# Turning the values of a two-way scan to rows in the feature stage instead of in the scan

### Which function is being tuned?

```python
def wkv7_scan(r, w, k, v, a, b, reverse):
    ...
    def step(S, inp):
        r_t, w_t, k_t, v_t, a_t, b_t = inp
        Sa = jnp.einsum('bhij,bhj->bhi', S, a_t)
        S = S * w_t[:, :, None, :] + Sa[..., None] * b_t[:, :, None, :] + v_t[..., None] * k_t[:, :, None, :]
        y = jnp.einsum('bhij,bhj->bhi', S, r_t)
        return S, y
    ...
    for d, (xw, xa, rev) in enumerate(((xw_f, xa_f, False), (xw_b, xa_b, True))):
        ...
        ys.append(wkv7_scan(hd(r), hd(decay), hd(kd), hd(v), -kk, kk * hd(iclr), rev))
    y = ys[0] + ys[1]
```

### What does the change do?

The values are turned in the feature stage: behind ten of its items, one for each 128 tokens, TensorE transposes the four tiles of values, and ScalarE copies them out of PSUM, in an order with the first heads of all four tiles ahead of the second heads, and stores them in a new DRAM tensor `vtok`. The scan loads each direction's values from it in four transfers of 64 rows, each row a run of 1 KB, straight into `tokv`, behind the last product of the step before. The turning of values, the copy behind it and the buffer `vb` are gone from the scan; the turning of `kt` moves up into the slots behind levels 1 and 2. The bulk store leaves the values out. In the last stage two semaphores are replaced by two older ones that count on.

```diff
+    vtok = nc.dram_tensor("vtok", (NT, RW), F32).ap()
...
-                pool.dma_start(feat[0:3 * RT].rearrange("t p n -> p t n"), zt[:, 0:3 * RT, :]).then_inc(z_stored, 16)
+                pool.dma_start(feat[0:2 * RT].rearrange("t p n -> p t n"), zt[:, 0:2 * RT, :]).then_inc(z_stored, 16)
...
+        V_AFTER = {2 * t + 3: t for t in range(NTT)}
...
+                    if n in V_AFTER:
+                        t = V_AFTER[n]
+                        if t >= 2:
+                            pe.wait_ge(vt_read, t - 1)
+                        for vf in range(RT):
+                            ins = pe.transpose(bank(3 + 4 * (t % 2))[:, vf * P:(vf + 1) * P],
+                                               zt[:, 2 * RT + vf, t * P:(t + 1) * P], ident[:, :])
+                        ins.then_inc(vt_psum, 1)
...
+                    if n in V_AFTER:
+                        t = V_AFTER[n]
+                        act.wait_ge(vt_psum, t + 1)
+                        if t >= 2:
+                            act.wait_ge(vt_stored[t % 2], 16 * (t // 2))
+                        act.copy(turned_v[:, t % 2].rearrange("p (h f k) -> p f h k", h=2, k=C),
+                                 bank(3 + 4 * (t % 2)).rearrange("p (f h k) -> p f h k", h=2, k=C))
+                        act.drain().then_inc(vt_read, 1)
+                        act.dma_start(vtok[t * P:(t + 1) * P, :], turned_v[:, t % 2]).then_inc(vt_stored[t % 2], 16)
+                for b in range(2):
+                    act.wait_ge(vt_stored[b], 16 * (NTT // 2))
...
-        NTOK = 3
+        NTOK = 2
...
-        TOKENS = {0: ((0, 0), (1, 0)), 1: ((0, 1),), 2: ((1, 1),), 3: ((0, 2),), 4: ((1, 2),)}
+        TOKENS = {0: ((0, 0), (1, 0)), 1: ((0, 1),), 2: ((1, 1),)}
...
-                            sp.wait_ge(tok_psum[d], NTOK * (g - 1) + 2)
-                        sp.dma_start(flat(vb[d]).rearrange("p (a b) -> p a b", b=2 * C),
-                                     feat[F_V:F_V + RT, :, first:first + 2 * C].rearrange("t p n -> p t n")
-                                     ).then_inc(vb_in[d], 16)
+                            sp.wait_ge(y_psum[d], 2 * g)
+                        for h in range(2):
+                            for c in range(2):
+                                sp.dma_start(flat(tokv[d][h * C:(h + 1) * C, c * RT:(c + 1) * RT]),
+                                             vtok[first + c * C:first + (c + 1) * C, h * RT * C:(h + 1) * RT * C]
+                                             ).then_inc(tokv_in[d], 16)
...
-                        if q == 1:
-                            pe.wait_ge(vb_in[dt], 16 * g + 16)
-                        x = (bt, vb, kt)[q][dt]
+                        x = (bt, kt)[q][dt]
...
                                 pe.wait_ge(tok_read[d], NTOK * (g + 1))
+                                pe.wait_ge(tokv_in[d], 64 * g + 64)
...
-                                ins = heads(at_bank(d, 3, f), km[d][:, i, 0], tokv[d][:, i], start=False)
+                                ins = heads(at_bank(d, 3, f), km[d][:, i, 0],
+                                            tokv[d][:, RT * place(d, c) + f], start=False)
...
-                        act.copy(flat((tokb, tokv, tokk)[q][dt]), bank(4 * dt + 1)).then_inc(tok_read[dt], 1)
+                        act.copy(flat((tokb, tokk)[q][dt]), bank(4 * dt + 1)).then_inc(tok_read[dt], 1)
```

More of the change, by code:

```diff
@@ L417, in build @@
         act_small = sem("act_small")
+        turned_v = at(E_ + 2 * KD * P, 2, RW)
+        vt_psum = sem("vt_psum")
+        vt_read = sem("vt_read")
+        vt_stored = [sem(f"vt_stored{b}") for b in range(2)]
+        V_AFTER = {2 * t + 3: t for t in range(NTT)}
         lam_dot = sem("lam_dot")
@@ L751, in build @@
         o2 += 2 * W
-        vb = [at(o2 + d * W, NI, C) for d in range(2)]
-        o2 += 2 * W
         bm = [at(o2 + d * 2 * W, NI, 2, C) for d in range(2)]
@@ L783, in build @@
         cin_free = [sem(f"cin_free{d}") for d in range(2)]
-        vb_in = [sem(f"vb_in{d}") for d in range(2)]
+        tokv_in = [sem(f"tokv_in{d}") for d in range(2)]
         zeroed = sem("zeroed")
@@ L946, in step @@
                                 i = 2 * f + place(d, c)
+                                j = RT * place(d, c) + f
                                 heads(at_bank(d, 1, f), state[d][:, f], ar[d][par][:, i, 1], stop=False)
-                                heads(at_bank(d, 1, f), tokv[d][:, i], km[d][:, i, 1], start=False, stop=False)
+                                heads(at_bank(d, 1, f), tokv[d][:, j], km[d][:, i, 1], start=False, stop=False)
                                 if f == 0:
@@ L952, in step @@
                                 heads(at_bank(d, 2, f), tokb[d][:, i], gu[d][:, f], stop=False)
-                                ins = heads(at_bank(d, 2, f), tokk[d][:, i], tokv[d][:, i], start=False)
+                                ins = heads(at_bank(d, 2, f), tokk[d][:, i], tokv[d][:, j], start=False)
                             ins.then_inc(y_psum[d], 1)
@@ L1834, in build @@
               (x6_in[1], 16 * (NTT // 2)), (xf_in, 0)]
-        rmsf = sem("rmsf")
-        yf_ready = sem("yf_ready")
         out_stored = sem("out_stored")
@@ L1847, in _ @@
                 for t in range(NTT):
-                    sp.wait_ge(yf_ready, t + 1)
+                    sp.wait_ge(h6_ready, NTT + t + 1)
                     sp.dma_start(out[t * P:(t + 1) * P, :], xf[:, t]).then_inc(out_stored, 16)
@@ L1858, in _ @@
                     act.activation(small[:, 16 + t:17 + t], small[:, t:t + 1], ACT.Sqrt,
-                                   bias=cst[:, 0:1], scale=1.0 / D).then_inc(rmsf, 1)
+                                   bias=cst[:, 0:1], scale=1.0 / D).then_inc(rms6_ready, 1)
             @block.vector
@@ L1864, in _ @@
                 for t in range(NTT):
-                    v.wait_ge(rmsf, t + 1)
+                    v.wait_ge(rms6_ready, NTT + t + 1)
                     v.reciprocal(small[:, 32 + t:33 + t], small[:, 16 + t:17 + t])
@@ L1868, in _ @@
                     v.scalar_tensor_tensor(xf[:, t], xf[:, t], small[:, 32 + t:33 + t], gf,
-                                           ALU.mult, ALU.mult).then_inc(yf_ready, 1)
+                                           ALU.mult, ALU.mult).then_inc(h6_ready, 1)
 def masks():
```

### Where does the old version spend its time?

One profiled execution on the slowest core, in us unless ns is written; L12 is line 12 of the kernel. 1 busy time (PEld: TensorE's weight loads), 2 busy tenths in 40 slices (PEclk: granted clock), 3 DMA queues, 4 the chain that ended last, 5 costly groups with the idle time before them and its releaser, 6 DMA issues. The chain is left out here.

```text
span 2839.6 us, 83889 instructions
## 1 busy us (share of the span) xinstructions
PE 2592.3 (91%) x36096; PEld 2048.7 (72%) x36096; DVE 1980.0 (70%) x3190; ACT 1397.2 (49%) x2105; POOL 302.9 (11%) x251
## 2 busy tenths in 40 slices
PE   5999987996999999969919999999999999999993
PEld 3455543664999999955518888888888888888882
DVE  4244137886777677651179888888988888889872
ACT  3211145776222232221126767666676676666662
POOL 0000000001321312212100110100011100000100
PEclk9999998998999899989959999999999999999997
DMA  3112216001323213044329999999999999999974
GB/s 120 48 37 96 94 71 250 1 1 45 85 56 85 56 48 85 12 159 170 111 97 349 319 332 326 327 320 320 344 322 325 328 326 325 316 332 336 320 252 165
DMA packets 283470, 547.40 MB, mean 193 GB/s; under 512 B 13376, under 2 KB 97088, under 8 KB 283168
## 3 DMA queue, kind: packets, MB, share of 16 engines
q1 hardware_dynamic: 274320, 508.63, 51.2%
q0 software_dynamic: 8848, 34.08, 4.6%
HBM read 490.24 MB, written 52.43 MB: 191 GB/s over the span
## 5 line engine op out<-in xcount | busy, mean ns | idle before, releaser
L1734 DVE SCALAR_TENSOR_TENSOR arena<-arena 128x1024 f16<-128x1024 f32 x768 | 898.4, 1220 | 49.6 <-ACT arena L1679 42.8
L1631 PE MATMUL ps<-arena 128*128 128x160 f16 x12288 | 857.4, 233 | 7.3 <-DVE arena L1769 4.2
L1631 PEld LDWEIGHTS ps<-arena 128*128 128x128 f16 x12288 | 853.8, 98 | 11.0 <-DVE arena L1769 4.6
L1679 ACT ACTIVATE arena<-arena 128x1024 f16<-128x1024 f32 x768 | 760.2, 1050 | 90.8 <-PE ps L1659 90.4
L878 PE MATMUL ps<-arena 64*64 64x32 f32 (+2 forms) x11520 | 434.0, 227 | 31.6 <-DVEq L1039 21.6
L878 PEld LDWEIGHTS ps<-arena 64*64 64x64 f32 x11520 | 416.1, 138 | 36.3 <-DVEq L1039 21.8
L1649 PE MATMUL ps<-arena 128*128 128x512 f16 x1536 | 342.6, 379 | 0.0
L387 PE MATMUL ps<-arena 128*128 128x512 f16 (+1 forms) x1584 | 285.7, 344 | 0.7 <-ACT arena L236 0.7
L1649 PEld LDWEIGHTS ps<-arena 128*128 128x128 f16 x1536 | 145.1, 98 | 176.9 <-DVE arena L1734 6.3
L387 PEld LDWEIGHTS ps<-arena 128*128 128x128 f16 x1584 | 154.9, 98 | 131.7 <-ACT arena L236 1.2
L1700 ACT ACTIVATE arena<-ps 128x160 f32<-128x160 f32 x256 | 77.8, 304 | 258.0 <-PE ps L1631 257.8
(11 more groups left out here) (227 smaller groups left out, 2792.8 us busy)
## 6 DMA issues: line engine op xcount, KB each, us to landing
arena<-w_gate SPq DMA_DIRECT2D x128, 1024.0 KB, 6.8
arena<-w_up SPq DMA_DIRECT2D x128, 1024.0 KB, 6.9
arena<-w_down SPq DMA_DIRECT2D x128, 1024.0 KB, 6.9
arena<-feat SPq DMA_DIRECT2D x120, 256.0 KB, 4.7
feat<-arena SPq DMA_DIRECT2D x20, 640.0 KB, 3.0
arena<-w_in SPq DMA_DIRECT2D x21, 512.0 KB, 4.0
arena<-tokens SPq DMA_DIRECT2D x20, 512.0 KB, 4.0
feat<-arena POOLq DMA_DIRECT2D x1, 7680.0 KB, 22.8
```

What stands on the lines that cost most here:

```text
L1631: ins = pe.matmul(ps[:, o:o + SLOTS], part(4 * c + 2 * w + k // 4, pw) [:, k % 4, f * P:(f + 1) * P], xT2[:, px, k], start=(k == 0 and i = ...
L1679: act.activation(split[k % SPLIT][:, q * PW:(q + 1) * PW], ring[k % RING][:, q * PW:(q + 1) * PW], ACT.Copy, scale=W_SCALE).then_inc(w_hi, 1)
L1734: v.scalar_tensor_tensor(split[k % SPLIT][:, WCH + q * PW:WCH + (q + 1) * PW], ring[k % RING][:, q * PW:(q + 1) * PW], W_SCALE, split[k % ...
```

### How fast was the old version?

| | us |
|---|---|
| profiled execution, its own time | 2841.82 |
| its span | 2839.6 |
| TensorE matmul busy | 2592.3 (91%) |
| VectorE busy | 1980.0 (70%) |
| ScalarE busy | 1397.2 (49%) |
| feature stage, first to last store issued | about 405 to 470 |
| scan, first load issued to last turning set | 691 to 1203 |

### What did the forecast say?

It took TensorE, busy almost throughout the scan, to set the pace together with VectorE's transposes. About 4 us added in the feature stage minus 6 us saved in the scan gave about 2 us less: 2844 us, range 2834 to 2856.

### Did it help?

The edit cost 1.9% of the run time.

The changed kernel takes 2902.0 us (median of 4 runs, 2876.8 to 2915.8), beside 2850.1 us for the kernel before (4 runs): ratio of the two 1.0188, 95% interval 1.0133 to 1.0243. It is slower by about 52 us.

A forecast was written before the change was run, and what follows sets the result against it.

The forecast's parts named there:

- The turning that is taken out: Scan: two of six turning sets leave each step, 20 sets of 1.16 us, about 23 us of TensorE work.
- hidden behind VectorE's chain: Scan, levels 3 and 4: the next products also await VectorE's transpose, so 0.3 us per slot, about 6 us for 20.
- The feature stage: Feature stage: forty added turns take about 8.5 us; three of TensorE's waits for VectorE hide some, leaving about 4 us.
- The loads of the values: Scan: the 1 KB loads land long before they are needed; no cost counted.
- The sum: Whole kernel: 4 us added in the feature stage minus 6 us saved in the scan, about 2 us less.
- the low stretch behind the pauses of the first levels: Scan, first levels: granted clock averages 0.68; a set takes 2.02 us instead of 1.16, a level's products 4.62 instead of 3.90.
- the way to the other side: Scan: new pauses at levels 3 and 4 bring another low-clock stretch, 1.4 us per step, about 2858 us; slower chance 0.12.
- the side case: Scan: a low-clock stretch once more in each step, 1.4 us each, kernel about 2858 us; slower by over 0.5% given 0.12.

### Why was the prediction wrong?

It forecast 2844 us and no measurable change; the kernel took 2902.0 us, slower by 1.9%. The main cause is TensorE's granted clock in the scan: it fell from 0.96 to 0.82 of 2.4 GHz because the change left two slots of each scan step empty (a slot is the place between two levels of the inversion where TensorE turns a set of operands). Filling only those slots again with products that nobody reads brought the kernel to 2850.3 us, within 0.5% of the kernel before, which took 2844.6 us beside it; emptying only those slots in the kernel before made it slower by 1.3%, at a clock of 0.85 in the scan.

- The turning that is taken out is worth about 23 us of TensorE work. Right: the scan's length times its clock went from 490 to 469 us.
- Most of that was reckoned to be hidden behind VectorE's chain, so that a slot gives back 0.3 us. Right in kind: at the one level compared at full clock, it took 4.46 us with an empty slot in place of 4.67, so 0.21 us, which would be some 4 us for all twenty slots.
- The feature stage was to cost 4 us more. A little too much: it grew by 1.4 us. Four transposes took 0.60 us where 0.85 us was reckoned, and most of them fitted the time in which TensorE had waited for VectorE.
- The loads of the values were to land long before they are needed. Right: no wait of TensorE in the scan ends on a transfer. VectorE's wait for the other inputs at the start of the scan went from 9.4 to 11.1 us.
- The sum took the clock for given. This is the step that failed. The prediction had seen the low stretch behind the pauses of the first levels and named its return as the way to the other side, but gave 12 in 100 to any slowdown beyond 0.5%, and priced it as one more stretch like that of level 2, at 1.4 us a step (its own rows, 2.02 us for 1.16 and 4.62 for 3.90, give nearer 1.6). The scan's stretch grew from 510.6 to 572.1 us, so by 6.1 us for each of its ten steps, although it had 21 us less to do. The price was too small because a fall does not end with its level: the kernel before had eight low stretches in its scan, seven of them 3 or 4 us long, 36 us in all; the changed kernel had sixteen, up to 34 us long, 208 us in all. In one of them a level took 6.8 us in place of 4.67. At that price, about 60 us for ten steps, the side case was the main case.

The Trainium skill, page "TensorE: Matmul & The Clock Gate", section "A second HAM failure mode: psum-queue depth-cycling", tells of a kernel in which short idle times between groups of matmuls made the clock swing between its two levels. This trace agrees in part: eight of the sixteen low stretches begin in the products behind a wait of 0.37 or 0.38 us at an emptied slot, and in the fifth step the clock was 1.00 ahead of such a wait and 0.50 behind it. With half a set of products put back into each of these slots those waits were gone, and the clock still fell.

What stays open: the exact condition of the fall, and how much of it is owed to the pauses at the emptied slots and how much to TensorE's lighter load. With half of the turning put back into the emptied slots the kernel still took 2861.6 us, at a clock of 0.89 in the scan of one profiled execution. And the fully filled kernel's ratio of 1.0023 (0.9998 to 1.0048) leaves room for a few us of cost in the loads and the feature stage.

### What carries over to other kernels?

Work on TensorE that another engine's chain hides anyway can pay for itself through the clock, as it did here. Before taking such work out, look at the granted clock of the stretch, at the pauses already there, and at the low stretches that follow them now. The gain is small (here 0.21 us of a 1.16 us set came back at full clock), and the risk is a good part of the stage at a low clock (here 208 of 572 us). Before a fall is priced, the longest low stretch that the trace shows (14 us here, once) deserves a look beside the usual one (3 or 4 us). When busy time rises while instructions fall, multiply a stretch's length by its clock before looking for a wait.

### What did the runs show of the hardware?

The clock can stay at 0.50 while TensorE is busy without a gap: for 32.00 us in the changed kernel and for 35.00 us in the one with half a set as filler. Work alone did not bring it back at once.

The runs of one kernel also differ by the clock. The changed kernel's four took 2876.8, 2898.6, 2905.4 and 2915.8 us at mean clocks of 0.939, 0.928, 0.924 and 0.921, and the one with half a set as filler spread from 2843.2 us at 0.952 to 2879.0 us at 0.939, while all 23 runs of the kernel before stayed within 2834.2 and 2855.9 us. So a stage between the two levels can have a wide spread of times, and one profile of it is a sample. It need not: the kernel before with emptied slots stayed within 2883.9 and 2886.1 us in its four runs, at clocks of 0.933 to 0.935.
